# Running the first two output tiles of a gate/up stage together as x arrives, with all squares on ScalarE

## What was changed

TensorE runs the k tiles of output tiles 0 and 1 together: k tiles 0 to 2 of tile 0, k tiles 0 and 1 of tile 1, k tile 2 of tile 1, and then for each of k tiles 3 to 7 first tile 0 and then tile 1. The norm's matmul follows, and then tile 2 and the rest. Weight units 1 and 2 are loaded one x tile earlier (after x tiles 1 and 4), and split earlier (after x tiles 1 and 6; before, after 3 and 7). All eight squares are computed by ScalarE, after the last x tile; GpSimd computes none here.

```diff
--- before.py
+++ after.py
@@ -349,7 +349,7 @@
         prm_loaded, cst_loaded, eps_set = sem("prm_loaded"), sem("cst_loaded"), sem("eps_set")
         xg_hi, xg_lo = sem("xg_hi"), sem("xg_lo")
         squared, sumsq, norm_sum, rms_ready, rstd_ready = (sem(v) for v in ("squared", "sumsq", "norm_sum", "rms_ready", "rstd_ready"))
-        first_squared = [sem(v) for v in ("first_squared_even", "first_squared_odd")]
+        first_squared = sem("first_squared")
         silu_ready, h_ready, h_hi, h_lo = sem("silu_ready"), sem("h_ready"), sem("h_hi"), sem("h_lo")
         hB_lo, side_kept, side_added, half_added = (sem(v) for v in ("hB_lo", "side_kept", "side_added", "half_added"))
 
@@ -440,8 +440,8 @@
             load(0)
             for k in range(NK):
                 sp.dma_start(x[:, k, :], x_in[:, k, :]).then_inc(x_loaded[k], 16)
-                if k in (2, 5):
-                    load(1 if k == 2 else 2)
+                if k in (1, 4):
+                    load(1 if k == 1 else 2)
             for n in range(3, PLAN["end"]):
                 load(n)
             for h in range(2):
@@ -507,7 +507,12 @@
 
             def gate_up(ph, wide, c0):
                 n, m = PLAN[ph], TILE[ph]
-                for i in range(2 * NF):
+                if ph == "gu0":
+
+                    for i, ks in ((0, range(3)), (1, range(2)), *((i, (k,)) for k in range(2, NK) for i in range(2) if i or k > 2)):
+                        split_unit(n + i, m + i, 0, x_parts, ALL, True, True, ks, (xg_lo, 0))
+                    norm(NORM[ph], c0)
+                for i in range(2 if ph == "gu0" else 0, 2 * NF):
                     k_wait = (xg_lo, NK * XSPLIT[ph]) if i == 0 else None
                     if wide:
                         wide_unit(n + i, m + i, 0, xhl_late, LATE, True, True, k_wait=k_wait)
@@ -1189,11 +1194,11 @@
                 gained(k, G_FFN1, 0)
                 if k == 4:
                     act.dma_start(cst[:], consts).then_inc(cst_loaded, 16)
-                if k in (3, 7):
-                    split_hi(1 if k == 3 else 2)
+                if k in (1, 6):
+                    split_hi(1 if k == 1 else 2)
             act.activation(sqsum[:, 0:T], x[:, 0, :], ACT.Square).then_inc(sumsq, 1)
-            for k in range(2, NK, 2):
-                act.activation(firstsq[:, k - 1, :], x[:, k, :], ACT.Square).then_inc(first_squared[0], 1)
+            for k in range(1, NK):
+                act.activation(firstsq[:, k - 1, :], x[:, k, :], ACT.Square).then_inc(first_squared, 1)
             split_hi(3)
             gate_up("gu0", 0, 0, hAhi)
             residual("down0", 3, G_MIX, 0)
@@ -1666,11 +1671,11 @@
             dve.tensor_scalar(conv_params, conv_params, 0.5, None, ALU.mult).then_inc(conv_prm, 1)
             for k in range(NK):
                 gained_lo(k, G_FFN1, 0, 0)
-                if k in (3, 7):
-                    split_lo(1 if k == 3 else 2)
+                if k in (1, 6):
+                    split_lo(1 if k == 1 else 2)
             for k in range(1, NK):
 
-                dve.wait_ge(first_squared[k % 2], (k + 1) // 2)
+                dve.wait_ge(first_squared, k)
                 dve.wait_ge(sumsq, k)
                 dve.tensor_tensor(sqsum[:, 0:T], sqsum[:, 0:T], firstsq[:, k - 1, :], ALU.add).then_inc(sumsq, 1)
             split_lo(3)
@@ -1816,9 +1821,6 @@
                 pool.dma_start(Chead[:], cache_head).then_inc(att_loaded, 16)
 
             pool.memset(eps[:], EPS).then_inc(eps_set, 1)
-            for k in range(1, NK, 2):
-                pool.wait_ge(x_loaded[k], 16)
-                pool.tensor_tensor(firstsq[:, k - 1, :], x[:, k, :], x[:, k, :], ALU.mult).then_inc(first_squared[1], 1)
             pool.dma_start(kv_kept_out, cache_kv).then_inc(cache_moved, 16)
             squares(1, TILE["down0"], 0)
             mixer()
```

## The program it belongs to

```python
def rmsnorm(x, g):
    xf = x.astype(jnp.float32)
    y = xf * lax.rsqrt(jnp.mean(xf * xf, axis=-1, keepdims=True) + NORM_EPS)
    return (y * g.astype(jnp.float32)).astype(x.dtype)

def swiglu(h, w_gu, w_down):
    g, u = jnp.split(h @ w_gu, 2, axis=-1)
    return (jax.nn.silu(g) * u) @ w_down

x = x + 0.5 * swiglu(rmsnorm(x, p['ffn1_norm'][layer]), p['ffn1_w_gu'][layer], p['ffn1_w_down'][layer])
```

## The kernel as it stood

| | before |
|---|---|
| median of 3 runs | 1115.69 us (1115.41 to 1116.77) |
| the profiled execution | 1116.97 us |
| its span, slowest core (of 8: 1107.4 to 1115.2) | 1115.2 us |
| TensorE matmul busy | 1060.7 us, 95% |
| VectorE busy | 804.1 us, 72% |
| ScalarE busy | 601.4 us, 54% |
| GpSimd busy | 208.8 us, 19% |
| mean granted TensorE clock of that core | 0.977 |

### Its profile

The page is one execution under the profiler, slowest core; times in us unless marked ns, Lnnn a source line. Parts: engine busy times, 40 slices in busy tenths (PEclk is TensorE's granted clock), DMA queues, the critical chain, the costliest instruction groups (busy, mean ns, idle before and its releaser), DMA issues.

```text
span 1115.2 us, 15470 instructions; the slowest of 8 cores (1107.4 to 1115.2 us)
## 1 busy us (share of the span) xinstructions
PE 1060.7 (95%) x5681; PEld 870.6 (78%) x5681; DVE 804.1 (72%) x1365; ACT 601.4 (54%) x994; POOL 208.8 (19%) x226
## 2 busy tenths in 40 slices
PE   5999999999999998999999989999999999798997
PEld 4888888888888777888887788999998676475664
DVE  6644444443334496899999977988778899868996
ACT  5423332222212354556575755766657888758885
POOL 2000000000112221256554644222221000000000
PEclk9999999999999997999999999999999999859999
DMA  7433333333333354444454377998776999958990
GB/s 223 120 105 96 95 95 95 95 91 98 90 97 98 91 160 111 91 92 97 106 111 95 86 212 238 328 327 263 216 241 171 335 321 341 325 197 277 324 323 11
DMA packets 53267, 192.02 MB, mean 172 GB/s; under 512 B 6208, under 2 KB 6368, under 8 KB 52920
## 3 DMA queue, kind: packets, MB, share of 16 engines
q1 hardware_dynamic: 51000, 181.20, 52.1%
q0 software_dynamic: 1904, 9.35, 5.3%
q10 hardware_dynamic: 288, 0.49, 0.2%
HBM read 188.37 MB, written 3.13 MB: 172 GB/s over the span
## 4 chain that ended last, share of the span: by engine, by line
PE 77%; DVE 13%; issue 4%; ACT 3%; DMA 3%; SPq 0%; DVEq 0%; ACTq 0%
PE psum L468 38%; PE psum L705 17%; PE psum L486 11%; PE psum L487 5%; DVE cacc L1309 2%; DVE wlo L1223 2%; DMA wraw<-w 2%; ACT whi L858 1%; DMA x<-x_in 1%; DVE yd L1422 1%; PE psum L811 1%; DVE xdd L1378 1%; DVE cbuf L1300 1%; PE psum L595 1%; PE psum L582 1%
## 5 line engine op out<-in xcount | busy, mean ns | idle before, releaser
L858 ACT ACTIVATE whi<-wraw 128x1024 fp32r<-128x1024 f32 (+1 forms) x345 | 357.6, 1046 | 311.8 <-PE psum L468 244.9
L1223 DVE TENSOR_TENSOR wlo<-wraw,whi 128x1024 fp32r<-128x1024 f32 (+1 forms) x314 | 383.3, 1234 | 110.6 <-ACT whi L858 107.7
L468 PE MATMUL psum<-xhl,whi 128*128 128x512 f32 (+1 forms) x1104 | 341.8, 392 | 11.9 <-DVE xhl L1229 11.7
L468 PEld LDWEIGHTS psum<-xhl,whi 128*128 128x128 f32 x1104 | 205.4, 191 | 55.4 <-issue 11.1
L468 PE MATMUL psum<-xhl,wlo 128*128 128x512 f32 (+1 forms) x552 | 214.2, 388 | 0.0
L468 PEld LDWEIGHTS psum<-xhl,wlo 128*128 128x128 f32 x552 | 105.4, 191 | 21.3
L486 PE MATMUL psum<-xhl_late,whi 128*128 128x400 f32 x352 | 104.0, 365 | 0.0
L1706 POOL TENSOR_TENSOR wlo<-wraw,whi 128x512 fp32r<-128x512 f32 x62 | 81.4, 1341 | 67.5 <-ACT whi L858 67.5
L487 PE MATMUL psum<-xhl_late,wlo 128*128 128x200 f32 x352 | 89.7, 255 | 0.0
L705 PE MATMUL psum<-whi,xchi 128*72 128x512 f32 (+1 forms) x208 | 79.1, 380 | 4.3 <-DVE xclo L1566 4.0
L705 PE MATMUL psum<-wlo,xchi 128*72 128x512 f32 (+1 forms) x208 | 78.3, 376 | 0.0
(11 more groups left out here) (273 smaller groups left out, 1782.4 us busy)
## 6 DMA issues: line engine op xcount, KB each, us to landing
wraw<-w SPq DMA_DIRECT2D x329, 512.0 KB, 7.7
wraw<-w SPq DMA_DIRECT2D x16, 384.0 KB, 3.5
A<-cum_rows POOLq DMA_DIRECT2D x16, 200.0 KB, 6.5
x<-x_in SPq DMA_DIRECT2D x8, 256.0 KB, 9.2
hends<-ssm_state_t POOLq DMA_DIRECT2D x1, 2048.0 KB, 13.4
ssm<-hends POOLq DMA_DIRECT2D x1, 2048.0 KB, 17.6
kv_kept<-cache_kv POOLq DMA_DIRECT2D x1, 480.0 KB, 5.0
cst<-consts ACTq DMA_DIRECT2D x1, 370.5 KB, 6.8
```

The costliest lines, as they stand in the source:

```text
L468: done = pe.matmul(tile_of(m, c0, c1), wt[s][:, k * P:(k + 1) * P], rhs[r](UNIT * a + k, c0, c1), start=first and k == 0 and i == 0, stop= ...
L858: act.activation(whi[n % NSPLIT][:, cols], wraw[SLOT[n]][:, cols], ACT.Copy).then_inc(weights_hi, 1)
L1223: dve.tensor_tensor(wlo[n % NSPLIT][:, cols], wraw[SLOT[n]][:, cols], whi[n % NSPLIT][:, cols].bitcast(F32), ALU.subtract).then_inc(weight ...
```

## A guess before measuring

The prediction took VectorE's seven sums, which the norm's matmul ahead of tile 2 needs, as the bound: 1115.7 - 1.5 (earlier norm) + 0.5 (TensorE's clock) = 1114.7 us, range 1112.4 to 1116.8.

## Timing with the edit

New time over old: 1.0024, so close to no change.

| | before | after |
|---|---|---|
| median | 1115.73 us (25 runs) | 1118.33 us (25 runs) |
| ratio after / before | | 1.0024 (95% interval 1.0017 to 1.0030) |
| span of the profiled execution, slowest core | 1115.2 us | 1117.1 us |

The kernel became slower by 2.6 us, 0.24%. Five of the 50 runs were 5% to 11% longer than the others; the ratio leaves them out.

The account below looks back on a forecast made before the run.

Parts of the forecast that it names:

- what the removal of GpSimd's squares does: VectorE's sums before the norm: low parts of x take 1.40 us instead of 2.19 us, sums start about 0.8 us earlier.
- The term of 1.5 us, x in time: Norm's matmul before tile 2: sums end near 26.7 us, it starts near 26.8 instead of 28.37 us, some 1.5 us won.
- The loads: New order of weight loads and splits in the first 30 us: given no size of its own.
- The clock behind the stop: TensorE around the norm's matmul: the new stop may bring the slow pace back; 0.5 us taken off the gain.
- the slow clock as the way to a longer time: Stop of 1 to 3 us before the norm: slow pace for 5 us, costing 2.4 us, ending at 1116.6 us.
- the expected gain: TensorE's first 30 us: tile 1, some 5.4 us, leaves the path, but the sums limit the gain to some 1.5 us.
- every microsecond won at the third tile: Unbroken matmuls from 29.39 us for 357.17 us: each microsecond of earlier start of the third tile should reach the end.

## Afterwards

### Why the prediction was wrong

**The main cause.** The kernel became 2.6 us slower because a 480 KB copy of a cache, DRAM to DRAM, moved from about 19.6 us to 1.3 us. It is a DMA that GpSimd issues, and in the program it stood behind GpSimd's four squares, each of which waits for an x tile. With the squares on ScalarE nothing held it back, and it shared the DMA engines with x and the first weights just while the kernel waits for x. With one wait added, so that the copy goes out once x has landed, the changed kernel took 1115.57 us (before: 1115.7 us; changed: 1118.33 us). With the copy moved ahead in the kernel before, and nothing else touched, it took 1119.23 us. With the squares moved to ScalarE alone it took 1118.41 us, the whole loss.

**The step that failed: what the removal of GpSimd's squares does.** The prediction counted it as 0.8 us won on VectorE and let x arrive as before. The shorter low parts are real: two low parts of x took 2.19 us beside a square of GpSimd and 1.41 us without one. But ScalarE started on the last x tile at 22.1 us instead of 18.5 us (medians of the cores); holding the copy back gave 2.7 of these 3.6 us back. The sums started at 24.1 us where 21.8 us were measured before. The copy's row with its start of 19.62 us was in the profile before. The prediction does not mention it, and does not ask what it waits for. About 1.0 us more of the late start on the last x tile comes from the new order of loads and splits: with the old one ScalarE started on it at 18.4 us. That did not move the sums.

**The term of 1.5 us, x in time.** That VectorE's sums are the bound was right: they took 5.46 us again, and it was their input that was late. But the prediction let the norm's matmul start 1.5 us earlier, at 26.8 us instead of 28.37 us, and that was too much even with x in time. It was read from the slowest core alone, where the norm's matmul started 1.0 us behind the sums' end. On cores 1, 4, 5 and 7 it started 0.05 to 0.12 us behind it, so the sums were the bound there already. Core 1 of the kernel before (the first row lasts until 27.18 us):

```profile
21.73 5.45 DVE L1675 TENSOR_TENSOR sqsum<-sqsum,firstsq 128x512 f32<-128x512 f32 x7
```

```profile
27.23 1.12 PE L506 MATMUL psum<-sqsum,cst 128*128 128x512 f32 x2
```

With the copy held back the norm's matmul started at 26.9 us in the median of the cores, where it was 27.8 us before: 0.9 us earlier. That this lies near the 26.8 us of the prediction is chance, as the prediction started from the 28.37 us of one late core.

**The loads.** The prediction gave the new order of weights and splits no price. With the old order put back and the copy held, the time was 1114.77 us against 1115.57 us with the new order, intervals overlapping: nothing that can be told apart.

**The clock behind the stop.** The prediction took off 0.5 us for it and named the slow clock as the way to a longer time, with 1116.6 us: five microseconds at the slow pace, as after a stop of 0.99 us at 17.60 us, while x came in. That reading was wrong: on this core, the slowest of the kernel before, the stop did not slow TensorE down, as its matmuls started 0.43 us apart well before it (two of them in 0.86 us here):

```profile
12.59 1.05 PE L468 MATMUL psum<-xhl,whi 128*128 128x512 f32 x2
...
13.45 0.63 PE L468 MATMUL psum<-xhl,wlo 128*128 128x512 f32 x1
```

The mechanism is there all the same, at a lower price than the 2.4 us of the prediction. In the changed kernel a stop of 2.14 us threw one core to 1.2 GHz and cost it 1.7 us; with the copy held, stops of 2.03 to 3.17 us did so on three cores, at 1.4 to 1.6 us each. As the metric is the slowest core, one core can be enough. But it is the smaller part: with the norm's matmul moved into tile 2, so that no core stops there, the changed kernel took 1117.29 us, 1.0 us less, with intervals that overlap.

**Where the expected gain went.** Tile 1 does get off the path: with the copy held, TensorE has finished tiles 0 and 1 a median of 1.4 us before the sums end, and stands still. The stop and the slow clock eat the gain, and the time is that of before. With the copy held and the norm's matmul in the middle of tile 2, the kernel took 1114.18 us (ratio 0.9986, 0.9976 to 0.9995): with these two edits the change pays, by 1.5 us. The prediction also let every microsecond won at the third tile reach the end; here the stage ended 2.8 us earlier in the median of the cores, and why only 1.5 us of that reached the end stays open.

### What to carry to other kernels

When work is taken off an engine, read what stands behind it in that engine's program: a DMA issue there goes out earlier, and at the start of a kernel it competes with the loads that everything waits for. Give such a transfer its own wait instead of relying on the work in front of it. And before moving a tile off the path, ask what the next instruction in order waits for: here a matmul that needs other engines' sums stood ahead of work that was ready, and cost the gain twice, by the stop and by the clock after it.

### What was not expected of the hardware

The stop at which TensorE's clock falls has no sharp length in these traces. Before the norm, a stop of 2.03 us (copy held back) dropped a core to 1.2 GHz, one of 2.16 us (copy held back, old order of loads) did not, and none up to 1.91 us did; each drop there cost 1.4 to 1.7 us. Earlier in the stage, while x came in, shorter stops had a fall with them: 1.65, 1.79 and 1.85 us on cores 0, 2 and 6 of the kernel before, 1.12 and 1.41 us on cores 2 and 7 with the squares moved alone. Core 6 of the kernel before, its stop and the stretch behind it (granted clock 0.50, which is 1.2 GHz):

```profile
16.93 1.04 PE L468 MATMUL psum<-xhl,whi 128*128 128x512 f32 x2 [1.85 <-DVE xhl L1229]
```

```profile
20.00:24.00 4.00, 3.44 (x8) 2.79 (x9) 3.79 (x6) 3.98 (x7) 0.64 (x1) 0.50 0.52 150
```

Such an early fall shows on 8 of the 24 cores in the three kernels where tile 1 waits for tile 0, and on none of the 40 in the five kernels that run both tiles together. With one traced execution of each kernel this is a hint, not shown: the joint order may spare TensorE such falls. What that is worth in time was not measured.

The copy also did more harm than its size. 480 KB early made the kernel before 3.5 us slower, while 480 KB at the 271 GB/s that core 4 of the kernel before moved in its first 20 us are an estimated 1.8 us. The DMA engines moved less in all while the copy was early: 239 to 263 GB/s by core in the changed kernel, against 267 to 272 GB/s before. Why is not shown.
